# The last Fourier column group computed mirrored, with its weight-row sums made by accumulating transfers

## What was changed

The last group becomes mirrored as well, its four odd steps first (`back_half`), then the four even ones for tile 0 and for tile 1, with new high-part buffers for its steps and new tail functions that interleave both tiles. The sums for units 4 to 15 are no longer VectorE's: GpSimd's queue starts, for each, a transfer that adds `w_back` rows to the loaded rows in SBUF, each one after the one before has landed. Four units of the modulation product move from this stage to earlier steps. The first three steps of the MLP are split before the tail, and the filler matmuls in it (`IDLE`) go from 17 to 6 and 14.

```diff
@@ -105,6 +105,8 @@
 
 def free_after(step):
 
+    if BY_TOKEN[1] <= step < ML_H:
+        return FN_H + (21 + (step - BY_TOKEN[1]) // 2 if step % 2 else 1)
     late = any(s + 4 <= step < s + 8 for s in BY_TOKEN)
     return step - (2 if late else 1) * HIR + 1
 
@@ -164,7 +166,7 @@
 HEAVY_FIRST = {18}
 
 
-MOD_MORE = ({62, 63, 77, 84, 97, 98, 128, 139, 140, 141}, {21, 61, 62, 63, 97, 98})
+MOD_MORE = ({61, 62, 63, 77, 84, 97, 98, 119, 128, 139, 140, 141}, {21, 61, 62, 63, 77, 84, 97, 98})
 
 
 def mod_slots():
@@ -174,8 +176,6 @@
                 continue
             if (18 <= s < 139 and s not in HEAVY or s in MOD_MORE[l] or l and s in (3, 6, 7)) and l * LH + s < BY_TOKEN[0] - 3:
                 yield l * LH + s
-    for s in (19, 20, 21, 22):
-        yield FN_H + s
     for q in range(2):
         for s in range(64):
             if s % 8 in (2, 3, 5, 6) and (q or s > 8):
@@ -230,7 +230,7 @@
 assert MOD_END[1] < LH + GATE_ROW[0] and max(step for step, j in MOD_AT.items() if j < MOD_LAST[GAP_PASS]) < BY_TOKEN[1]
 
 
-IDLE = 17
+IDLE = (6, 14)
 
 XN_PART = (slice(0, 512), slice(512, 1024), slice(1024, D))
 
@@ -251,7 +251,6 @@
 assert ML_H // 2 - FN_H // 2 == len(FN_SLOTS) - 2
 
 
-ADDED_AT = (0, 2, 5, 7, 9, 11, 13, 15)
 IN_TWO = range(FN_H // 2, ML_H // 2)
 TURN = [sum((2 if v in IN_TWO else 1) for v in range(u + 1) if SLOT[v] == SLOT[u]) for u in range(len(SLOT))]
 BEFORE = [max([v for v in range(u) if SLOT[v] == SLOT[u]], default=None) for u in range(len(SLOT))]
@@ -356,6 +355,7 @@
         zero_raw = at("zero_raw", [P, D], A + 4)
         zero_w = at("zero_w", [P, D], A + 44, F32R)
         back = at("back", [P, 2, 512], A + 28)
+        zlast = at("zlast", [P, MT, 512], A + 4)
         zero_sum = at("zero_sum", [P, KT // 2, P + 1], A + 12)
         pq = at("pq", [P, 2, 2, SEQ], A + 17)
         mix = at("mix", [P, 2, 2, SEQ], A + 21)
@@ -410,7 +410,7 @@
         M = [banks[:, 4 + i, :] for i in range(4)]
         pair = [flat_banks[:, 1024 * i:1024 * (i + 1)] for i in range(4)]
         MODCOL = 480
-        GAP_SUMS = banks[:, 1, 0:32]
+        GAP_SUMS = banks[:, 0, 0:32]
 
         def bank(g):
             return banks[:, g, :]
@@ -489,6 +489,9 @@
 
         def hi_part(step, n):
 
+            if BY_TOKEN[1] <= step < ML_H:
+                i = (step - BY_TOKEN[1]) // 2
+                return (whi[i] if step % 2 else early[1][:, i, :])[:, 0:n]
             for i, s in enumerate(BY_TOKEN):
                 if s <= step < s + 4:
                     return early[i][:, step - s, 0:n]
@@ -496,12 +499,18 @@
 
         def split_hi(act, step):
             u, n = step // 2, half_of(step)
-            if FN_H <= step < BY_TOKEN[1] and step % 2 == 0:
-                act.wait_ge(both_added, fourier_unit(step) + 1)
+            if FN_H <= step < ML_H and step % 2 == 0:
+                i = fourier_unit(step)
+                if i < 4:
+                    act.wait_ge(sel_set, 6 + i if i else 5)
+                else:
+                    act.wait_ge(both_added, 16 * (i - 3))
             else:
                 arrived, n_in = loaded(step)
                 act.wait_ge(arrived, n_in)
-            if step >= HIR:
+            if ML_H <= step < ML_H + HIR:
+                act.wait_ge(token_done, 6)
+            elif step >= HIR:
                 act.wait_ge(half_used, free_after(step))
             nc.scalar.activation(hi_part(step, n), raw[SLOT[u]][:, (step % 2) * n:(step % 2) * n + n],
                                  ACT.Copy).then_inc(hi_ready, 1)
@@ -815,6 +824,14 @@
                         pool.wait_ge(ab_val, g + 1)
                         w = nc.gpsimd.tensor_tensor(zero_sum[:, g, :], AB[:, 2 * g, 0:P + 1], AB[:, 2 * g + 1, 0:P + 1], ALU.add)
                     w.then_inc(pow_set, 1)
+                    for i in range(4, 16):
+                        u = FN_H // 2 + i
+                        two, cols = slice(2 * (i % 4), 2 * (i % 4) + 2), slice(512 * (i // 4), 512 * (i // 4) + 512)
+                        pool.wait_ge(raw_in[SLOT[u]], 16 * TURN[u])
+                        if i > 4:
+                            pool.wait_ge(both_added, 16 * (i - 4))
+                        nc.gpsimd.dma_start(slot(u, 4, 512)[:, 0:2, :], w_back.rearrange("g p n -> p g n")[:, two, cols],
+                                            accum_op=ALU.add).then_inc(both_added, 16)
 
         @block.scalar
         def _(act):
@@ -1114,7 +1131,7 @@
                 nc.scalar.activation(flat(pq[:, i % 2, :, :]), bank(i), ACT.Copy).then_inc(f_pq, 1)
                 act.wait_ge(f_pq, i + 1)
                 if i == 0:
-                    act.wait_ge(sel_set, 5)
+                    act.wait_ge(sel_set, 6)
                 nc.scalar.activation(Hhi[:, 8 + 2 * i:10 + 2 * i, 1:P], pq[:, i % 2, :, P + 1:], ACT.Copy, scale=2.0).then_inc(f_hi, 1)
                 if i:
                     turned_hi(i - 1)
@@ -1128,41 +1145,42 @@
             nc.scalar.activation(zero_w[:, :], zero_raw[:, :], ACT.Copy).then_inc(f_hi, 1)
 
             def back_copied(n):
-                act.wait_ge(half_used, FN_H + 8 * n + 8)
+                if n < 3:
+                    act.wait_ge(half_used, FN_H + 8 * n + 8)
+                else:
+                    act.wait_ge(token_done, 6)
                 if n >= 2:
                     act.wait_ge(both_out_of, n - 1)
                 nc.scalar.activation(back[:, n % 2, :], bank(7 - 4 * (n % 2) - (n + 1) % 2)[:, :], ACT.Copy).then_inc(back_out, 1)
 
-            def other_tile(t, part):
-
-                rest, own = slice((1 - t) * P + 1, (2 - t) * P), slice(t * P, t * P + 1)
-                nc.scalar.activation(H[:, part, 8:, rest], H[:, part, 0:8, rest].bitcast(F32), ACT.Copy)
-                w = nc.scalar.activation(H[:, part, 8:, (1 - t) * P:(1 - t) * P + 1], H[:, part, 0:8, own].bitcast(F32), ACT.Copy)
-                if part:
-                    w.then_inc(f_hi, 1)
-
-            for s in range(32):
-                if s and FN_H + s + AHEAD < ML_H:
+            def both_squared(n):
+                act.wait_ge(both_out_of, n + 1)
+                row_squares([otok[:, t, n * 512:(n + 1) * 512] for t in range(MT)], n)
+                act.wait_ge(row_sq, 2 * (4 * DEPTH + n) + 2)
+                act.sem_inc(acc_act, 1)
+
+            for s in range(24):
+                if s:
                     split_hi(act, FN_H + s + AHEAD)
-                if s in (12, 14):
-                    other_tile(0, (s - 12) // 2)
-                if s in (28, 29):
-                    other_tile(1, s - 28)
                 if s and s % 8 == 0:
                     back_copied(s // 8 - 1)
                 if s > 8 and s % 8 == 1:
-                    n = s // 8 - 1
-                    act.wait_ge(both_out_of, n + 1)
-                    row_squares([otok[:, t, n * 512:(n + 1) * 512] for t in range(MT)], n)
-                    act.wait_ge(row_sq, 2 * (4 * DEPTH + n) + 2)
-                    act.sem_inc(acc_act, 1)
+                    both_squared(s // 8 - 1)
+            for s in range(27, 31):
+                split_hi(act, FN_H + s)
+            back_copied(2)
+            split_hi(act, FN_H + 31)
+            both_squared(2)
+            back_copied(3)
+            for s in range(AHEAD):
+                split_hi(act, ML_H + s)
             for t in range(MT):
-                token_end(1, t)
-                row_square(acc[1][:, t * 512:(t + 1) * 512], 3, t)
+                act.wait_ge(both_out_of, 3 + t + 1)
+                row_square(zlast[:, t, :], 3, t)
+                if t:
+                    act.wait_ge(x_rstd, DEPTH + 2 + 1)
+                    nc.scalar.activation(xn[:, 0, 0:D // 2], X[:, 0, 0:D // 2], ACT.Copy, scale=sc[:, RS + 2:RS + 3]).then_inc(x2_xn, 1)
                 x_squares(1, t)
-                if t == 0:
-                    split_hi(act, ML_H)
-                    split_hi(act, ML_H + 1)
             act.wait_ge(row_sq, 2 * 4 * (DEPTH + 1))
             act.sem_inc(acc_act, 1)
 
@@ -1189,8 +1207,6 @@
                 nc.scalar.activation(Hhi[:, f, :], vtmp[:, f, :], ACT.Copy).then_inc(rounded, 1)
             for p in range(1, AHEAD):
                 x2_value(p)
-                if p == 1:
-                    split_hi(act, ML_H + 2)
                 x2_round(p)
 
             def whole_squares(j):
@@ -1284,10 +1300,6 @@
 
                 dve.wait_ge(x_part, 4 * stage + 2 * t + 2)
                 nc.vector.tensor_reduce(sc[:, MS + 2 + t:MS + 3 + t], sc[:, XP + XN * t:XP + XN * t + XN], AX_X, ALU.add).then_inc(x_ms, 1)
-                if stage == 1 and t == MT - 1:
-                    mods_added(GAP_PASS, GAP_SUMS)
-                    dve.wait_ge(mod_out, GAP_PASS + 1)
-                    nc.vector.scalar_tensor_tensor(A2[:, :], mod(4), 1.0, ng(2), ALU.add, ALU.mult).then_inc(a2_ready, 1)
                 dve.wait_ge(x_rstd, DEPTH + 2 * stage + t + 1)
 
             def scaled_rows(a, gain, n, squared):
@@ -1598,7 +1610,7 @@
 
                 u = FN_H // 2 + i
```

(119 more changed lines are left out.)

## What the kernel has to compute

```python
def fourier_mix(h):
    B, L, D = h.shape
    hg = h.astype(F32).reshape(B, L, 8, 256)
    return jnp.fft.fftn(hg, axes=(1, 3)).real.reshape(B, L, D).astype(h.dtype)
...
        sh1, sc1, g1, sh2, sc2, g2 = jnp.split((silu_c @ w_mod[i] + b_mod[i])[:, None, :], 6, axis=-1)
        h_lat = modulate(rms_norm(x, norm_g[i, 0]), sh1, sc1)
        y_lat = fourier_mix(h_lat) @ fnet_w_out[slot]
        x = x + g1 * rms_norm(y_lat, norm_g[i, 1])
        x = x + g2 * rms_norm(sqrelu_mlp(modulate(rms_norm(x, norm_g[i, 2]), sh2, sc2), w_mlp_in[i], w_mlp_out[i]), norm_g[i, 3])
```

## Where the time went without the edit

| | |
|---|---|
| median of 3 runs | 1661.75 us (1661.17 to 1661.76) |
| the profiled execution | 1660.37 us, span 1658.5 us, granted clock 1.00 |
| TensorE busy over the span | 1648.7 us (99%) |
| VectorE / ScalarE / GpSimd busy | 1203.0 (73%) / 862.8 (52%) / 34.7 us (2%) |
| stage 878 to 894 us: PE, DVE, ACT busy | 16.00, 15.63, 12.11 us; DMA share 0.82, 277 GB/s |
| stage 894 to 911 us: PE, DVE, ACT busy | 17.00, 13.56, 11.26 us; DMA share 0.76, 248 GB/s |
| stage 911 to 932 us: PE, DVE, ACT busy | 19.58, 12.63, 11.50 us; DMA share 0.16, 47 GB/s |
| last work of GpSimd ahead of the groups (`zero_sum`) | ends at 853.9 us |

### Its profile

How to read it: one execution, slowest core, us unless ns; L and a number is a source line. 1 busy time by engine, 2 the same in 40 slices (tenths; PEclk the granted TensorE clock), 3 DMA queues, 4 the chain that set the end, 5 groups by cost and what they waited for, 6 DMA issues and landing times.

```text
span 1658.5 us, 22308 instructions
## 1 busy us (share of the span) xinstructions
PE 1648.7 (99%) x8906; PEld 1424.1 (86%) x8906; DVE 1203.0 (73%) x1298; ACT 862.8 (52%) x1225; POOL 34.7 (2%) x53
## 2 busy tenths in 40 slices
PE   9999999999999999999999999999999999999998
PEld 8899888888889988888888788888888888888886
DVE  6888788889877877889779678776554555555655
ACT  7676656444656665644466654434443444334443
POOL 0000000000100000000030000000000000000000
PEclk9999999999999999999999999999999999999999
DMA  9698898999788878799688369887655665656563
GB/s 337 214 326 270 263 327 283 337 347 345 261 284 289 272 263 287 267 334 372 220 263 274 109 224 323 317 302 234 199 178 195 186 192 188 227 181 196 184 203 127
DMA packets 225495, 423.03 MB, mean 255 GB/s; under 512 B 10168, under 2 KB 93272, under 8 KB 223064
## 3 DMA queue, kind: packets, MB, share of 16 engines
q1 hardware_dynamic: 223312, 418.38, 74.3%
q10 hardware_dynamic: 2080, 3.22, 0.5%
HBM read 417.35 MB, written 14.70 MB: 261 GB/s over the span
## 4 chain that ended last, share of the span: by engine, by line
PE 90%; DVE 4%; issue 2%; ACT 1%; DMA 1%; POOL 1%; SPq 0%; POOLq 0%; ACTq 0%; DVEq 0%
PE banks L517 89%; DVE wlo L513 1%; DVE modacc L1319 1%; DMA X<-in_x 1%; DMA modw<-in_w_mod 1%; PE banks L1908 1%; ACT whi L506 1%; PE banks L1870 0%; POOL zero_sum L816 0%; POOL AB L813 0%; DVE otok L1238 0%; DVE msq L1238 0%; ACT junk L829 0%; PE banks L1879 0%; DVE X L1280 0%
## 5 line engine op out<-in xcount | busy, mean ns | idle before, releaser
L513 DVE TENSOR_TENSOR wlo<-raw,whi 128x1024 fp32r<-128x1024 f32 (+2 forms) x561 | 663.3, 1189 | 349.6 <-ACT whi L506 347.3
L506 ACT ACTIVATE whi<-raw 128x1024 fp32r<-128x1024 f32 (+2 forms) x561 | 573.2, 1030 | 548.9 <-PE banks L517 512.9
L517 PE MATMUL banks<-H,whi 128*128 128x512 f32 x2048 | 659.5, 398 | 0.8 <-DVE H L1238 0.7
L517 PEld LDWEIGHTS banks<-H,wlo 128*128 128x128 f32 x2048 | 384.9, 188 | 88.5
L517 PE MATMUL banks<-whi,Y 128*128 128x512 f32 x1472 | 456.4, 390 | 0.2 <-DVE wlo L513 0.2
L517 PE MATMUL banks<-H,wlo 128*128 128x256 f32 x2048 | 402.7, 278 | 0.0
L517 PEld LDWEIGHTS banks<-whi,Y 128*128 128x128 f32 x1472 | 276.3, 188 | 58.8 <-issue 1.3
L517 PEld LDWEIGHTS banks<-H,whi 128*128 128x128 f32 x2048 | 317.1, 189 | 1.7 <-issue 0.8
L517 PE MATMUL banks<-wlo,Y 128*128 128x512 f32 x768 | 298.8, 389 | 0.0
L1319 DVE SCALAR_TENSOR_TENSOR modacc<-modw,cvx,modacc 128x1024 f32<-128x1024 f32 x188 | 240.4, 1279 | 17.3 <-DMA modw<-in_w_mod 17.1
L517 PEld LDWEIGHTS banks<-wlo,Y 128*128 128x128 f32 x768 | 144.2, 188 | 29.7
(11 more groups left out here) (261 smaller groups left out, 1380.6 us busy)
## 6 DMA issues: line engine op xcount, KB each, us to landing
modw<-in_w_mod SPq DMA_DIRECT2D x192, 512.0 KB, 6.5
raw<-in_w_in SPq DMA_DIRECT2D x72, 1024.0 KB, 5.7
raw<-in_w_mlp_in SPq DMA_DIRECT2D x64, 1024.0 KB, 5.6
raw<-in_w_mlp_out SPq DMA_DIRECT2D x64, 1024.0 KB, 5.1
raw<-in_w_o SPq DMA_DIRECT2D x32, 1024.0 KB, 7.2
w_back<-in_w_fnet SPq DMA_DIRECT2D x32, 256.0 KB
raw<-in_w_fnet SPq DMA_DIRECT2D x16, 512.0 KB, 5.0
raw<-w_back SPq DMA_DIRECT2D x16, 512.0 KB, 6.6
```

The lines of the kernel that those rows point to most:

```text
L506: nc.scalar.activation(hi_part(step, n), raw[SLOT[u]][:, (step % 2) * n:(step % 2) * n + n], ACT.Copy).then_inc(hi_ready, 1)
L513: nc.vector.tensor_tensor(wlo[SLOT[u]][:, part], raw[SLOT[u]][:, part], hi_part(step, n).bitcast(F32), ALU.subtract).then_inc(lo_ready, 1)
L517: return nc.tensor.matmul(o, a, b, start=start, stop=stop, skip_group_check=True)
```

## Measured

The kernel now needs 2.4% more time.

The changed kernel takes 1701.74 us (median of 4 runs, 1698.97 to 1702.98) against 1661.72 us before, a ratio of 1.0242 with a 95% interval of 1.023 to 1.0254. Its profiled execution has a span of 1697.2 us. Forecast were 1656.5 us and a range from 1652.5 to 1667 us.

What follows compares the result with a forecast made beforehand. TensorE was taken to bound the stage except in the tail. From 1661.72 us, minus 7.6 (mirroring), plus 1.3 and minus 0.8 (tail), some 0.5 (odd steps) and 1.5 (stalls) lost: 1656.5 us, range 1652.5 to 1667.

Steps and rivals of the forecast that it cites:

- the last sum is needed near 908.7 us: Twelve chained accumulates, started at about 853.9 us, must land the last near 908.7 us: 4.57 us each.
- partial stalls: Waits from the twelve chained accumulates in the last group, counted as 1.5 us lost.
- its way to the other side: Accumulates at 6.6 us each: the last lands at 933 us, 24 us late, time about 1679 us; chance of slower 0.19.
- The DMA share: Share of the DMA engines already about 0.8 before the change, named beside the accumulates' landing times as a risk.
- mirroring takes off 7.6 us: Last group: 24.4 us plain against 16.78 us mirrored, from 24 of its 98 matmuls and gaps such as 0.73 us.
- the odd steps at the group's start: Four steps opening the last group, whose products (1.4 us a step) outrun two splits each: some 0.5 us lost.
- VectorE's saved additions bring nothing: Taking the sums off VectorE gains nothing, since it did not hold TensorE up in the earlier groups.
- The tail gets 1.3 us longer, then 0.8 shorter: After the last product: subtraction 0.7 and GpSimd's power 0.55 us, plus 1.3; a split before ScalarE's transposed tiles done earlier, minus 0.8.

## Afterwards

### Why the prediction was wrong

The main cause: the last sum of mirrored weight rows was complete only at 951.10 us, and the group's last products waited for it. It was made by the last of twelve transfers that add in SBUF, each issued only after the one before had landed. From 855.34 to 951.10 us they went at 7.98 us each, where the forecast allowed 4.57; one wait in it, up to 872.56 us, was for a unit's own load. With the same sums made by VectorE and the mirrored group kept, the last sum was complete at 911.71 us and the kernel took 1657.94 us instead of 1701.74.

How firmly the last landing sets the end is seen across the four versions that differ only in these transfers. Landing and span are those of the profiled execution, in the last row one of 1660.46 us:

| transfers | last landing | span | span less landing | median |
|---|---|---|---|---|
| adding, chained (the change) | 951.10 | 1697.2 | 746.1 | 1701.74 |
| copying, chained | 936.00 | 1681.4 | 745.4 | 1682.64 |
| adding, four in flight | 927.17 | 1672.6 | 745.4 | 1675.67 |
| copying, four in flight | 916.63 | 1660.4 | 743.8 | 1662.72 |
| none, sums on VectorE (last sum 911.71) | | 1658.5 | | 1657.94 |

Point by point:

- **Forecast: the last sum is needed near 908.7 us, so 4.57 us for each transfer, and 1.5 us are lost in partial stalls.** The deadline held within a few us: 951.1 - 908.7 = 42.4 us late, less the 3.2 us that mirroring gave, makes 39.2, and 40.0 were measured. What failed is the step after it, that the chain would land nearly in time and cost 1.5 us. The profile before already had 6.6 us to landing for a plain transfer of this size, and the average that a chain goes by was taken to be near 4.6 without any row for it, against the only row that bore on it. The prediction named this very course as its way to the other side, at 1679 us; the mechanism of that rival was right, and its size was 6.6 us where 7.98 came. Even with the engines to itself an accumulate took 6.1 us, and the next was issued 0.5 us later: twelve of them need 79 us, where 54.8 us were allowed. A plain copy alone needs 4.1 + 0.5 = 4.6 us, so 4.57 us each was about what the lightest transfer of this size would have needed on empty engines.
- **Why 7.98 and not 6.6.** The adding. With the same chain, twelve transfers that add went at 7.98 us each and twelve that copy at 6.56, the 0.5 us to the next issue included; alone, such a link is 6.6 and 4.6 us. The last ten accumulates took 7.36 us on average from issue to landing, 5.73 to 9.70. The Trainium skill, in "Collectives: The Full Stack", section "The bandwidth ceiling: the fold count and why AG ≠ RS ≠ AR", puts the cost of an add in a ring collective down to its two source reads and gives a measured ratio of 1.93 between AllGather, which copies, and ReduceScatter, which adds. The runs here agree in kind: 272 packets for an accumulate and 144 for a copy of the same 0.52 MB. With four accumulates in flight beside the loads, a byte added took 1.93 times the engine time of a byte loaded.
- **The two parts of the cost.** Of the 43.8 us, giving up the chain (four in flight) takes off 26.1; giving up the adding (copies) takes off 19.1; both together 39.0, less than the sum of 45.2, since either alone shortens the same wait. The DMA engines were full in both versions with four in flight: share 1.09 at about 300 GB/s with adding, 1.02 to 1.04 at about 380 GB/s with copies. So the chain was not the whole cause, and four in flight did not save the change; more than four were not tried.
- **The DMA share.** The prediction saw about 0.8 before the change, and did not add the accumulates to it. An accumulate took 2.2% of 1697.2 us / 12 = 3.1 us of all 16 engines, and one is due for each unit's 4.2 us of TensorE: 0.74 on top of 0.8.
- **Forecast: mirroring takes off 7.6 us, less 0.5 us for the odd steps at the group's start.** From the third group's zero rows to the last product it was 932.38 - 906.16 = 26.22 us before and 931.60 - 909.43 = 22.17 us with VectorE's sums: 4.05 us less. The 24 matmuls that fall away are worth about 5.4 us, at 0.68 us for three, and the plain group's waits for splits, 1.4 us, are gone; but TensorE's new waits in the odd steps took 2.49 us back, with VectorE making the sums as well.
- **Forecast: VectorE's saved additions bring nothing.** For the first three groups this was right: TensorE did not wait in them with VectorE's sums either. For the last it is doubtful: with twelve additions VectorE was busy 13.00 of 13 us from 903 to 916 us, just where two splits of 1.2 us face 1.4 us of products. How much of the 2.49 us the additions caused stays open: in the version with copies in flight VectorE had none, but there late data held TensorE up.
- **Forecast: the tail gets 1.3 us longer, then 0.8 shorter.** From the last product to the norm of tile 1 it was 6.15 us before and 977.48 - 970.21 = 7.27 us after: plus 1.1, near the forecast. The split taken out of ScalarE's way gave 0.4 us and not 0.8: from the transposes of tile 1 to the fourth block of transposes in the MLP it was 14.97 us before and 14.61 us with VectorE's sums. The tail as a whole is 0.8 us longer, and 4.05 - 0.8 gives the 3.2 us by which the medians differ.
- **Not forecast at all: the clock.** TensorE was idle from 936 to 940 us, and its granted clock was 0.50 between 940 and 960 us, the level of 1.2 GHz. The Trainium skill, "TensorE: Matmul & The Clock Gate", section "What's actually happening", names 1.2 GHz as the level of a TensorE that has been idle, and the trace agrees with its 0.50. The last 56 matmuls of the chain took 15.30 us, and 13.02 us with the sums on VectorE, where the clock was 1.00: 2.3 us more. From the last sum to the last product it was even so 19.1 us against 19.9, since there six of VectorE's splits still had to follow the last sum.

Still open is what fewer accumulates would cost, which leave room on the DMA engines: fewer than eight were not tried, nor transfers issued at other times.

### What to carry to other kernels

Give a chain of transfers its own line in the sum: number times the time from issue to landing, the idle round trip included, against the latest moment at which the last is needed. Then add the transfers' engine time, about twice for an adding one, to the DMA share of the very stretch. Here that share was 0.8 and had no room for them, while VectorE had room for the sums. A rival that rests on a row weighs more than a hope that rests on none.

### What was not expected of the hardware

- An accumulate of 512 KB from GpSimd's queue took 6.1 us alone and 9.0 us beside the loads with four in flight (median); a copy from the same queue took 4.1 us alone. The Trainium skill, "DMA: Bandwidth & Descriptors", section "Anatomy of one DMA — SWDGE (gpsimd) path", gives 2.0 us plus bytes / 436e3, an estimate of 3.2 us here; the copy alone took 4.1, and the measurement decides.
- The accumulates slowed the other queue's loads as well: `w_fnet` rows landed after 7.5 us instead of 5.0 with the chained accumulates, and after 9.0 us with four in flight. With chained copies it was 5.7 us.
- GpSimd was itself busy with an issue for 1.20 us per accumulate and 0.72 us per copy; in the chain its next issue mostly followed 0.5 us after a landing.
